# An up projection with high and low halves side by side, earlier weight splits, and a fused layer norm

## The edit

Six edits. (1) The a and b tiles of feed-forward steps 2 to 21 use `wide_product`: one product of 512 columns (high and low halves) in place of two of 256 for `wh`; the low half's sum lands in the right half of the bank, ScalarE copies it to SBUF and VectorE adds the halves; the silu then reads SBUF. (2) High weight parts and gates of the convolution's first projection, and one high part at the start of each feed-forward part, stand elsewhere in ScalarE's order; VectorE's taps are divided otherwise between the gates. (3) Each `modulation` in the expert stage is called one place earlier, the first ahead of the loop. (4) The last d tile's low part stands ahead of the last gated low part. (5) The layer norm reads the mean from PSUM, takes gain and inverse root in one instruction per chunk, and puts the bias into the silu, in eight pieces. (6) 15 small products of ones (`keep_busy`) stand around the layer norm's sum of squares.

```diff
         hc_high, hc_low = sem("hc_high"), sem("hc_low")
+        a_right, b_right = sem("a_right"), sem("b_right")
+        b_summed, silu_made = sem("b_summed"), sem("silu_made")
         right_moved, activated = sem("right_moved"), sem("activated")
...
+        def up_no(layer, f, it=None):
+            n = (NF - 2) * layer + f - 1
+            return n if it is None else it * FF_UNROLL + n
         def sm(b, k):
...
                     for k in range(KC):
-                        if ready is not None and m == 0 and k % 2 == 0:
-                            pe.wait_ge(ready, k // 2 + 1)
+                        if ready is not None and m == 0:
+                            pe.wait_ge(ready, k + 1)
                         last = mm(ps[:, m * T:(m + 1) * T], w[:, k, :], src[:, k, :],
...
                         return
-                    split_product(n, [(psr[b][:, 0:T], chunk(k), *h_parts(k)) for k in range(KC)], (0,), it=it, per=per, turn=turn)
+                    wide_product(n, psr[b], it, per, turn)
...
             fills(mean_of(mean_ps, (KC - 1,)), ("mean", 0))
+            keep_busy(6)
             norm(10, KC)
+            keep_busy(9)
             for c in range(4):
...
                             ahead(("a", layer, 0), it)
-                        else:
-                            ahead(("b", layer, 1), it)
                         drained(act, ("fa", layer, f))
...
                             ahead(("a", layer, 1), it)
-                            h_highs(turn, shift, (2, 3))
+                            h_highs(turn, shift, (2,))
+                            ahead(("b", layer, 1), it)
+                            h_highs(turn, shift, (3,))
                         else:
...
                         return
+                    used(act, TILE_NO["a", layer, f], it, per)
+                    A(rights[0], psr[b][:, T:2 * T], ACT.Copy).then_inc(a_right, 1)
                     ahead(("a", layer, f), it)
-                    used(act, TILE_NO["a", layer, f], it, per)
-                    A(fs[:, f % 2, :], psr[b][:, 0:T], ACT.Silu).then_inc(bank_drained[b], 1)
+                    act.wait_ge(bank_drained[b], at(it, 2 * FF_UNROLL, lambda g: g // NB + 1, GROUP_NO["fa", layer, f]))
+                    A(fs[:, f % 2, :], fs[:, f % 2, :], ACT.Silu).then_inc(silu_made, 1)
+                    used(act, TILE_NO["b", layer, f], it, per)
+                    A(rights[1], psr[GROUP_NO["fb", layer, f] % NB][:, T:2 * T], ACT.Copy).then_inc(b_right, 1)
                     ahead(("b", layer, f), it)
...
             def gate_of(c):
-                if c >= 2:
+                if c >= 3:
                     highs_after(("pw1", 2 * c), ("pw1", 2 * c + 1))
                 if c < 2:
+                    highs_after(("pw1", 4 + c))
                     act.wait_ge(rescaled, c + 1)
...
             rootof(10)
-            for q in range(4):
-                if q < 3:
-                    act.wait_ge(ln_made, q + 1)
-                else:
-                    act.wait_ge(normed, 6)
-                A(cv[:, 2 * q:2 * q + 2, :], xc[:, 2 * q:2 * q + 2, :], ACT.Silu).then_inc(silued, 1)
+            for c in range(KC):
+                act.wait_ge(ln_made, c + 1)
+                A(cv[:, c, :], xc[:, c, :], ACT.Silu, bias=par("ln_b")[:, c:c + 1]).then_inc(silued, 1)
             logs_ready()
...
             drained(dve, ("rt", 1))
+            modulation(0)
             for c in range(UT, J):
...
                        ("uw", c))
-                if c % 2 == 0:
-                    modulation((c - UT) // 2)
+                if c % 2 == 0 and c < J - 2:
+                    modulation((c - UT) // 2 + 1)
             act_out = arena[:, :].rearrange("p (j t) -> p j t", t=T)
...
                     if f > 1:
+                        dve.wait_ge(a_right, up_no(layer, f, it))
+                        TT(fs[:, f % 2, :], psr[ba][:, 0:T], rights[0], ALU.add).then_inc(bank_drained[ba], 1)
                         split_low(nc.vector, TILE_NO["d", layer, f - 1], it, per)
...
                         return
-                    dve.wait_ge(bank_drained[ba], at(it, 2 * FF_UNROLL, lambda g: g // NB + 1, ga))
-                    used(dve, TILE_NO["b", layer, f], it, per)
-                    TT(fg[:, f % 2, :], psr[bb][:, 0:T], fs[:, f % 2, :], ALU.mult).then_inc(bank_drained[bb], 1)
+                    dve.wait_ge(b_right, up_no(layer, f, it))
+                    TT(psr[bb][:, T:2 * T], psr[bb][:, 0:T], rights[1], ALU.add).then_inc(b_summed, 1)
+                    dve.wait_ge(b_summed, up_no(layer, f, it))
+                    dve.wait_ge(silu_made, up_no(layer, f, it))
+                    TT(fg[:, f % 2, :], psr[bb][:, T:2 * T], fs[:, f % 2, :], ALU.mult).then_inc(bank_drained[bb], 1)
                     dve.wait_ge(bank_drained[bb], at(it, 2 * FF_UNROLL, lambda g: g // NB + 1, gb))
                     nc.vector.nop().then_inc(gated, 1)
+                    if it is None and f == NF - 1:
+                        split_low(nc.vector, TILE_NO["d", layer, NF - 1])
                     dve.wait_ge(fg_high, q if it is None else it * FF_UNROLL + q)
...
                 over_ff(dve, step)
-                split_low(nc.vector, TILE_NO["d", layer, NF - 1])
                 if layer == 0:
...
             st.n += len(chunks)
-            taps = [1] + [4 * (i + 1) for i in range(len(PE_CONV))] + [CONV]
+            taps = (1, 4, 5, 8, 12, 16, CONV)
             for i, (k0, k1) in enumerate(zip(taps, taps[1:])):
...
             ps = full(dve, ("mean", 0))
-            drains(TS(ms[:, :], ps[:, 0:T], 1.0 / D, None, ALU.mult), ("mean", 0))
-            drained(dve, ("mean", 0))
             for c in range(0, KC, 2):
-                TT(xc[:, c:c + 2, :], cv[:, c:c + 2, :], ms[:, :].unsqueeze(1).broadcast_to([P, 2, T]), ALU.subtract)\
-                    .then_inc(centred, 1)
+                STT(out=xc[:, c:c + 2, :], in0=ps[:, 0:T].unsqueeze(1).broadcast_to([P, 2, T]), scalar=-1.0 / D,
+                    in1=cv[:, c:c + 2, :], op0=ALU.mult, op1=ALU.add).then_inc(centred, 1)
             dve.wait_ge(centred, 4)
+            drains(nc.vector.nop(), ("mean", 0))
             norm(10)
-            n0 = st.n
-            st.n += 4
-
-            def scaled(q):
-                TT(xc[:, 2 * q:2 * q + 2, :], xc[:, 2 * q:2 * q + 2, :], rinv[:, :].unsqueeze(1).broadcast_to([P, 2, T]),
-                   ALU.mult).then_inc(dve_step, 1)
-
-            scaled(0)
-            for q in range(4):
-                if q < 3:
-                    scaled(q + 1)
-                dve.wait_ge(dve_step, n0 + q + 1)
-                for c in (2 * q, 2 * q + 1):
-                    ins = TS(xc[:, c, :], xc[:, c, :], par("ln_g")[:, c:c + 1], par("ln_b")[:, c:c + 1], ALU.mult, ALU.add)
-                ins.then_inc(ln_made if q < 3 else normed, 1)
+            for c in range(KC):
+                STT(out=xc[:, c, :], in0=xc[:, c, :], scalar=par("ln_g")[:, c:c + 1], in1=rinv[:, :],
+                    op0=ALU.mult, op1=ALU.mult).then_inc(ln_made, 1)
             shift_low(4, mod(1, 3))
...
```

## The program it belongs to

```python
def conformer_conv(h, pw1_w, pw1_b, dw_w, dw_b, ln_g, ln_b, pw2_w, pw2_b):
    a, g = jnp.split(h @ pw1_w + pw1_b, 2, axis=-1)
    u = a * jax.nn.sigmoid(g)
    u = depthwise_conv(u, dw_w) + dw_b
    u = jax.nn.silu(layernorm(u, ln_g, ln_b))
    return u @ pw2_w + pw2_b

def swiglu(h, w1, w3, w2):
    return (jax.nn.silu(h @ w1) * (h @ w3)) @ w2
...
    x = x + mod_l[2] * y_l
    x = x + mod_l[5] * swiglu(modulate(rmsnorm(x, ffn_norm_g[i]), mod_l[3], mod_l[4]),
                              ffn_w1[i], ffn_w3[i], ffn_w2[i])
```

## Where the time went without the edit

| what | value |
|---|---|
| median of 3 runs | 1806.58 us |
| the profiled execution | 1805.95 us, span 1804.2 us |
| TensorE busy | 1702.4 us (94%) |
| VectorE busy | 1084.7 us (60%) |
| ScalarE busy | 897.9 us (50%) |
| GpSimd busy | 760.5 us (42%) |
| TensorE's share of the chain that ended last | 81% |
| granted TensorE clock, mean | 0.982 |

### Its profile

The page is one execution under the profiler, slowest core; times in us unless marked ns, Lnnn a source line. Parts: engine busy times, 40 slices in busy tenths (PEclk is TensorE's granted clock), DMA queues, the critical chain, the costliest instruction groups (busy, mean ns, idle before and its releaser), DMA issues.

```text
span 1804.2 us, 32461 instructions
## 1 busy us (share of the span) xinstructions
PE 1702.4 (94%) x11328; PEld 1528.5 (85%) x11328; DVE 1084.7 (60%) x1910; ACT 897.9 (50%) x1447; POOL 760.5 (42%) x411
## 2 busy tenths in 40 slices
PE   9978999999999877999999999979999989899998
PEld 8757999999888766888888879947999987689998
DVE  2774375912543598877887877372644469464444
ACT  5453455555555676554545554252544453344444
POOL 4500568887888897000000004400455644015553
PEclk8989999999999999999999999999999999899999
DMA  6302555555888401888878863302555643046553
GB/s 221 106 24 76 170 175 179 182 180 205 281 287 282 150 1 47 280 284 295 291 285 291 291 241 113 94 1 86 171 179 182 183 133 117 19 148 192 180 184 120
DMA packets 86336, 312.36 MB, mean 173 GB/s; under 512 B 9840, under 2 KB 9840, under 8 KB 86128
## 3 DMA queue, kind: packets, MB, share of 16 engines
q1 hardware_dynamic: 85968, 309.35, 51.3%
q0 software_dynamic: 288, 1.97, 0.3%
HBM read 310.23 MB, written 1.05 MB: 173 GB/s over the span
## 4 chain that ended last, share of the span: by engine, by line
PE 81%; POOL 6%; DVE 5%; issue 4%; ACT 3%; DMA 0%; DVEq 0%; POOLq 0%; ACTq 0%
PE psr L754 30%; PE psr L1040 19%; PE acc_all L754 7%; PE psr L814 6%; POOL sq L2461 5%; PE psr L817 3%; PE psr L742 3%; PE psr L947 2%; PE psr L703 1%; PE psr L1226 1%; POOL wl L507 1%; PE psr L852 1%; ACT wh L498 1%; PE acc_all L1138 1%; DVE wl L507 1%
## 5 line engine op out<-in xcount | busy, mean ns | idle before, releaser
L507 POOL TENSOR_TENSOR wl<-ring,wh 128x1024 fp32r<-128x1024 f32 x266 | 645.0, 2426 | 659.6 <-ACT wh L498 655.1
L498 ACT ACTIVATE wh<-ring 128x1024 fp32r<-128x1024 f32 x458 | 482.9, 1055 | 457.5 <-PE psr L754 308.9
L754 PE MATMUL psr<-hb,wh 128*128 128x256 f32 x3056 | 405.7, 286 | 11.4 <-issue 4.0
L754 PEld LDWEIGHTS psr<-hb,wh 128*128 128x128 f32 x3056 | 384.6, 194 | 16.1 <-issue 10.6
L507 DVE TENSOR_TENSOR wl<-ring,wh 128x1024 fp32r<-128x1024 f32 x192 | 239.0, 1245 | 161.4 <-ACT wh L498 160.3
L1040 PE MATMUL psr<-wh,hb 128*128 128x512 f32 x1024 | 253.1, 390 | 1.9 <-DVE hb L2152 1.9
L1040 PEld LDWEIGHTS psr<-wh,hb 128*128 128x128 f32 x1024 | 192.2, 188 | 41.8 <-issue 2.0
L754 PE MATMUL psr<-hb,wl 128*128 128x256 f32 x1528 | 217.1, 286 | 0.8 <-POOL wl L507 0.8
L754 PEld LDWEIGHTS psr<-hb,wl 128*128 128x128 f32 x1528 | 199.1, 194 | 1.8 <-POOL wl L507 1.7
L2466 POOL DMA_DIRECT2D arena<-in_consts x1 | 0.8, 757 | 360.4 <-DVE x L2176 360.4
L1576 ACT ACTIVATE hb<-arena 128x256 fp32r (+1 forms) x128 | 53.4, 418 | 174.3 <-PE psr L1040 172.1
(11 more groups left out here) (355 smaller groups left out, 2390.7 us busy)
## 6 DMA issues: line engine op xcount, KB each, us to landing
ring<-in_peer_u SPq DMA_DIRECT2D x128, 512.0 KB, 3.6
ring<-in_peer_v SPq DMA_DIRECT2D x128, 512.0 KB, 4.8
sq<-in_ada_w SPq DMA_DIRECT2D x96, 512.0 KB, 3.6
ring<-in_ffn_a SPq DMA_DIRECT2D x44, 512.0 KB, 4.1
ring<-in_ffn_b SPq DMA_DIRECT2D x44, 512.0 KB, 3.5
ring<-in_ffn_d SPq DMA_DIRECT2D x44, 512.0 KB, 3.5
ring<-in_pw SPq DMA_DIRECT2D x24, 512.0 KB, 3.5
ring<-in_w_in SPq DMA_DIRECT2D x18, 512.0 KB, 3.5
```

Of the source, the lines that this page charges most:

```text
L498: nc.scalar.activation(wh[:, q % 2, :], ring[:, s, :], ACT.Copy).then_inc(high_ready, 1)
L507: eng.tensor_tensor(wl[:, q % 2, :], ring[:, n % NS, :], wh[:, q % 2, :], ALU.subtract)\
L754: return mm(out, w, a, start=start, stop=stop, skip_group_check=True)
```

## Forecast, written ahead of the run

The prediction took TensorE to bound both feed-forward parts and the layer norm to lie wholly on the path. It summed 7 (wide tiles) + 3.5 (norm and clock) + 1.5 (convolution) + 2 (earlier starts) = 14 us, so 1792.5 us, range 1786 to 1800.

## Timing with the edit

The kernel needs nearly the same time, 0.48% less.

The changed kernel took 1798.0 us (median of 5 runs, 1794.94 to 1800.43) beside 1808.73 us for the kernel before (5 runs, 1806.22 to 1810.72). The ratio is 0.9952, with a 95% interval of 0.9935 to 0.9968: 8.7 us (5.8 to 11.8) faster. The difference of the two medians is 10.7 us; against 36 later runs of the kernel before (medians 1805.53 and 1805.49 us) it is 7.5 us, and the 8.7 us of the ratio are the figure used here.

A forecast was written before the change was run, and what follows sets the result against it.

The forecast's parts named there:

- Wide tiles go from 2.88 to 2.80 us, 7 us in all, all on the path: Feed-forward up tiles: wide products shorten each tile from 2.88 to 2.80 us; 80 tiles give about 7 us.
- No new wait in the feed-forward steps: Feed-forward steps: added ScalarE copies and VectorE additions fit, with about half a microsecond of slack before TensorE needs the low part.
- Fused norm 1.5 us, clock 2 us: Layer norm: no mean copy and earlier silu save about 1.5 us; products of ones may hold the clock, 2 us counted.
- Earlier modulation and earlier last low parts, 2 us: GpSimd begins the gather about a microsecond sooner; each feed-forward part's last low part gives another half; 2 us in all.
- Earlier high parts in the convolution part, 1.5 us: Convolution's first projection, where TensorE idles 6.7 of 40 us: earlier high parts may give back about 1.5 us.

## Looking back

### Why the prediction was right in its direction and too large in its sum

The forecast was 1792.5 us, 14 us faster; measured were 1798.0 us and a ratio of 0.9952 (0.9935 to 0.9968), 8.7 us. The main cause of the gain is the fused layer norm. In the traces the stretch of layer norm and second projection is 5.9 us shorter: 2.1 us because the serial steps are shorter, and 3.8 us because behind TensorE's shorter pauses the granted clock stays at 2.4 GHz. With the fused norm alone put into the kernel before, that stretch lost the same 5.9 us, the kernel ran at a ratio of 0.9977 (0.9964 to 0.9991), and the mean clock of its ten runs was 0.9864 against 0.9845. The second cause is smaller in the timed runs than in the traces: the wide up tiles shorten a feed-forward step from 8.64 to 8.47 us, and alone in the kernel before they took 5.5 us off the two parts, but 2.9 us (0.2 to 5.6) off the time. With all of the change but the wide products the kernel ran at a ratio of 0.9963 (0.995 to 0.9975).

Two steps of the forecast failed: the 2 us for earlier work ahead of the gather and at the ends of the feed-forward parts, and the step from 7 us of shorter products to 7 us of time, which had no term for the clock that TensorE loses elsewhere. Step by step:

- "Wide tiles go from 2.88 to 2.80 us, 7 us in all, all on the path": the tile was right (8.64 to 8.47 us a step, twice 0.085), the 7 us were not. With the tiles made narrow again the traces of the two parts grew by 5.7 us; with them alone they shrank by 5.5. The chain has 19 steady steps a part, which give 3.3 us; the start of the wide steps gives nothing (13.0 us both before and with the wide tiles alone), and the end of a part, behind its last steady step, takes about 0.5 back (3.2 to 3.6 and 4.0 to 4.6 us). In the timed runs less came out: with narrow tiles the changed kernel took 1797.8 us, no more than with wide ones. Its mean clock was then 0.9874 and not 0.9840, at most 6.1 us over the span, which can cancel the 5.7.
- "No new wait in the feed-forward steps": right for the steady steps, wrong for their start. An edit that the prediction did not price, the earlier high part of the first wide tile, lets GpSimd's subtraction overlap VectorE's last normalising: 3.75 us instead of 2.39, and 2.31 us for one VectorE instruction instead of 0.48. With that part back in its old place the two stages were 0.6 and 0.7 us shorter, in one run. The Trainium skill, "SBUF — State Buffer", section "SBUF: two separate sides", says that VectorE operations with two SBUF inputs and GpSimd operations exclude each other on a shared port pair. The trace agrees: the VectorE instruction that was under way ended 0.28 us after GpSimd's, and the next one took its usual 0.47.
- "Fused norm 1.5 us, clock 2 us": both terms were too small. The fused steps gave 2.1 us, seen when the old norm was put back: 1.4 up to the projection and 0.7 of waits on the silu inside it. The clock gave 1.7 us in the sum of squares, which was left out, and 2.2 in the projection (3.8 for the whole stretch, whose first piece differs by 0.1 the other way). The means was named wrongly too: the products of ones were to fill the pause, but without them the clock stayed at 1.00 in both stretches and the kernel at a ratio of 0.9956 against 0.9952. With the old norm they did hold it (1.00 in one run), so they would have been another way to the same clock. The Trainium skill, "TensorE: Matmul & The Clock Gate", section "What's actually happening", says that the array's clock is low by default and that activity releases it. The traces agree in the direction: after a wait of 2.06 us the sum of squares ran slowly in the kernel before, after 1.60 us with the fused norm alone at full rate.
- "Earlier modulation and earlier last low parts, 2 us": this step failed. GpSimd did begin the gather's work earlier, but TensorE's wait before the first gather product is 3.67 us in both traces. In the kernel before, ScalarE's part of that work ended 0.16 us ahead of GpSimd's, so no more was to be won, and in the changed one ScalarE comes last. Moving the last low part shows at most half a microsecond in one layer (177.5 without it, 177.0 with it) and nothing in the other.
- "Earlier high parts in the convolution part, 1.5 us": 2.0 us in the trace, of which a part is clock. No run undid this edit alone. Kernels that all had it read 88.2 to 88.9, those without it 89.8 to 90.3. The readings of 88.2 have a mean clock of 0.98 over this part, all others 0.96, so at equal clock the edit shows 0.9 to 1.4 us.

Added up, the trace's edited stages give 12.7 us, near the forecast's 14, with terms that missed in both directions. That nearness is in part luck of the two traces: the one of before has a clock as low as the lowest of 36 later runs (0.982, their mean is 0.9844), the one of the changed kernel the highest of its five (0.986, on the mean 0.9840). Over the runs the two kernels have the same mean clock to within 0.001. The 12.7 us without their clock, 3.8 at the norm and 0.6 to 1.1 in the convolution part, are 7.8 to 8.3 us as an estimate, close to the measured 8.7 (5.8 to 11.8). So what the norm wins in clock is lost again elsewhere in the timed runs of the changed kernel. One such place is seen: at the start of the wide steps of the second part, where the clock stayed at 1.00 in the trace of the changed kernel, it fell to 0.57 in the one without products of ones, and the part took 1.4 us more. That is the price of one such fall. Where the rest is lost, and whether the wide tiles bring it, stays open.

### What to carry to other kernels

Where a serial chain on other engines makes TensorE pause at the edge of losing its clock, price the clock of what comes behind the pause as well as the pause: here 2.1 us of fused steps came with 3.8 us of clock. A shorter pause and filler products each held the clock here, and one of the two was enough. Before counting an earlier start on one engine, name who comes last at that join and how far behind the next one is, and before making a producer earlier, look at what its consumer will then overlap. Compare a trace's mean clock with that of the timed runs before adding up stages from it.

### What the runs showed of the hardware

- A small difference in a pause went with a different clock: 2.4 us from the last product of the mean to the next (with no product between) was followed by products at a lower granted clock (0.80 to 0.83 in that stretch) in both kernels that had it without filler, and 2.0 us by 1.00 in both that had that without filler. Each is one trace.
- The same code after the same kind of pause can run at either clock: at the start of the second part's wide steps the granted clock was 1.00 in the trace of the changed kernel and 0.75, then 0.57 in the one without products of ones, 1.4 us more.
- VectorE's three-operand instructions and GpSimd's 128x1024 subtraction hold each other up: GpSimd took 3.75 us for 2.39 while four of them ran at its start, and the one issued during its work took 2.31 us for 0.48, ending 0.28 us after GpSimd. In the kernel before, VectorE instructions that read one operand from PSUM kept their 0.42 us beside it.
- Identical untouched stages differ between executions: the first norm's sum of squares took 3.3 to 3.4 or 5.6 to 5.7 us, and the 423 us stage behind it 419.3 and 419.8 in two of eight traces.
